# A hybrid decoder layer: plain weight copies in line with the x tiles, and half of the token tiles turned by transposing transfers

## The edit

TM, KV and the first half of QN are loaded as float32 by plain copies in SyncE's queue, placed between the x tiles, into scratch space (`raws`), and GpSimd converts them into their slots. The second half of QN is loaded by GpSimd's queue behind W1V. Tiles 8 to 15 are scaled on VectorE, which also applies the norm's gain (`gmix`, a new input), and a transposing transfer in SyncE's queue turns each into `uT`; their step C is gone. For tiles 0 to 7, step C now stands ahead of A and B of the tile two further on. The numbers of spare products change, and 16 are added ahead of the first `tm` group. The constants are queued behind the last transposing transfer.

```diff
+DIRECT = ('TM', 'KV')
+TURNED = 8
+BY_DVE = (1, 2, 3, *range(TURNED, 16))
-IDLE_MM = (8, 18, 4)
+IDLE_MM = (12, 12, 6, 4)
+IDLE_TM = 16
...
-        if i + 2 < 16:
-            order += [('A', i + 2), ('B', i + 2)]
...
-        order.append(('C', i))
+        if i < TURNED:
+            order.append(('C', i))
+        if i + 2 < 16 and i != 3:
+            order += [('A', i + 2), ('B', i + 2)]
...
+        if i == 3:
+            order += [('A', 5), ('B', 5)]
...
+        RAW_OF = [('TM', 0, 1152), ('TM', 1152, 2304)] + [('KV', 1024 * j, 1024 * j + 1024) for j in range(4)] + [('QN', 0, 2048)]
...
+        def buffer_free(w, n):
+
+            if n - 4 < TURNED:
+                w.wait_ge(turned, n - 3)
+            else:
+                w.wait_ge(ut_in[n - 4], 16)
...
+        def inputs_turned(w, tokens):
+
+            w.wait_ge(u_set, min(tokens, TURNED))
+            for i in range(TURNED, tokens):
+                w.wait_ge(ut_in[i], 16)
...
-                    w.wait_ge(slot_in[0], 16)
-                    w.wait_ge(u_set, kind[1] + 1)
+                    if kind[1] == 0:
+                        for _ in range(IDLE_TM):
+                            spare_product()
+                    w.wait_ge(weights_cast, 2)
+                    inputs_turned(w, kind[1] + 1)
...
+                    if n >= TURNED:
+                        w.wait_ge(gmix_in, 16)
+                        dve.scalar_tensor_tensor(out=xn[n % 4], in0=xs[n % NXS], scalar=rstd[:, n:n + 1], in1=gmix, op0=ALU.mult, op1=ALU.mult).then_inc(xn_by_dve, 1)
+                        continue
...
-            load('TM')
...
-            load('KV')
-
-            w.wait_ge(x_in[3], 16)
-            load('QN')
...
+            for j, (name, c0, c1) in enumerate(RAW_OF):
+                w.wait_ge(raw_in[j], 16)
+                pool.tensor_copy(out=slot_ap(STREAM.index(name))[:, c0:c1], in_=raws[j]).then_inc(weights_cast, 1)
...
                     load('W1V')
+                    load('QN')
...
+            def turn_input(i):
+                w.wait_ge(*normalised(i))
+                sp.dma_start(out=uT[:, :, token_rows(i)], in_=xn[i % 4], transpose=True).then_inc(ut_in[i], 16)
+
             x_tile(0)
             sp.dma_start(out=prm[:, :], in_=prm_d).then_inc(prm_in, 16)
             for i in range(1, NXS):
-                if i == 4:
-
-                    w.wait_ge(kv_in[0], 16)
                 x_tile(i)
+                for j in {1: (0, 1), 3: (2, 3), 4: (4, 5), 5: (6,)}.get(i, ()):
+                    name, c0, c1 = RAW_OF[j]
+                    sp.dma_start(out=raws[j], in_=wall_d[BLK[name], :, c0:c1]).then_inc(raw_in[j], 16)
             for kind, n in front:
                 if kind == 'A' and n >= NXS:
                     x_tile(n)
+                    if n == TURNED - 1:
+                        sp.dma_start(out=gmix, in_=gmix_d).then_inc(gmix_in, 16)
+                    if n - NXS >= TURNED:
+                        turn_input(n - NXS)
                 elif kind == 'consts':
+                    for i in range(16 - NXS, 16):
+                        turn_input(i)
+                    w.wait_ge(weights_cast, 7)
```

More of the change, by code:

```diff
@@ L22 @@
 NBLK = len(_names)
-PIECES = {'TM': [(0, 2304)], 'KV': [(1024 * j, 1024 * j + 1024) for j in range(4)]}
+PIECES = {'QN': [(2048, 4096)]}
+DIRECT = ('TM', 'KV')
 STREAM = ['TM', 'KV', 'QN', 'W1V', 'FOX0', 'FOX1', 'X2', 'X3', 'FOX2', 'FOX3']
@@ L53, in host_weights @@
     wall[BLK['TM'], :, 0:2304] = np.concatenate([vs, vw, gate, f_l], 1).reshape(8, 128, 288).transpose(1, 0, 2).reshape(128, 2304)
-    wall[BLK['QN']] = _std_block(q_n)
+    wall[BLK['QN']] = np.concatenate([w.reshape(8, 128, 256).transpose(1, 0, 2).reshape(128, 2048) for w in (q_n[:, :256], q_n[:, 256:])], 1)
     for p in range(4):
@@ L86, in host_weights @@
     prm[:, 176:240] = np.asarray(inp['cmp_w2_v'][0], np.float32)
-    return wall, prm, gfin, gmlp
+    gmix = np.ascontiguousarray(np.broadcast_to(np.asarray(inp['norm_mix'][0], np.float32)[None, :], (128, 1024)))
+    return wall, prm, gfin, gmlp, gmix
 def host_consts():
@@ L157 @@
 NXS = 6
-BY_DVE = (1, 2, 3)
+TURNED = 8
+BY_DVE = (1, 2, 3, *range(TURNED, 16))
 EARLY_GATES = tuple(range(1, 8))
-IDLE_MM = (8, 18, 4)
+IDLE_MM = (12, 12, 6, 4)
+IDLE_TM = 16
 MM = 0.2157
@@ L540, in build_program @@
     gfin_d = nc.dram_tensor('gfin', [128, 1024], F32, kind='ExternalInput').ap()
+    gmix_d = nc.dram_tensor('gmix', [128, 1024], F32, kind='ExternalInput').ap()
     gmlp_d = nc.dram_tensor('gmlp', [128, 1024], F32, kind='ExternalInput').ap()
@@ L589, in build_program @@
         slot_in = [sem('slot_in%d' % s) for s in range(NSLOT)]
-        kv_in = [sem('kv_in%d' % j) for j in range(4)]
+        raw_in = [sem('raw_in%d' % j) for j in range(7)]
+        weights_cast = sem('weights_cast')
         w1k_in, gmlp_in, gfin_in = sem('w1k_in'), sem('gmlp_in'), sem('gfin_in')
@@ L596, in build_program @@
         h_in = [sem('h_in%d' % i) for i in range(16)]
+        ut_in = {i: sem('ut_in%d' % i) for i in range(TURNED, 16)}
+        gmix_in = sem('gmix_in')
         vt_in = [sem('vt_in%d' % i) for i in range(16)]
@@ L661, in build_program @@
         for pos, name in enumerate(STREAM):
-            if name in BLK and name != 'KV':
+            if name in BLK and name not in DIRECT:
                 slot_loads[pos % NSLOT] += 16
@@ L725, in build_program @@
         spx, cneg, tsum, cref, r1 = (Carver(fv1_off + 512 * j).alloc([128], F32) for j in range(5))
+        gmix = Carver(pt_off).alloc([1024], F32)
         svkv = slot_ap(1).rearrange('p (j k n) -> p j k n', j=4, k=8)
         svtm = slot_ap(0)[:, 0:2304].rearrange('p (k n) -> p k n', k=8)
-        svqn = weights('QN', 8)
+        svqn = [slot_ap(2)[:, 2048 * j:2048 * j + 2048].rearrange('p (k n) -> p k n', k=8) for j in range(2)]
+        raws = [Carver(4608 * j).alloc([1152], F32) for j in range(2)]
+        raws += [Carver(32768 + 4096 * j).alloc([1024], F32) for j in range(4)]
+        raws += [Carver(16384).alloc([2048], F32)]
+        RAW_OF = [('TM', 0, 1152), ('TM', 1152, 2304)] + [('KV', 1024 * j, 1024 * j + 1024) for j in range(4)] + [('QN', 0, 2048)]
         w1s = [w.rearrange('p (i m) -> p i m', i=32) for w in (w1kb, slot_ap(STREAM.index('W1V')))]
@@ L843, in product, with spare_product @@
                 i.then_inc(sig, 1)
+            def spare_product():
+                pe.matmul(out=banks[7][:, :], lhsT=identb[:, :], rhs=identb[:, :].unsqueeze(1).to_broadcast([128, 4, 128]), start=True, stop=True)
             for step, n in front:
@@ L850, in tensor_program @@
                     for _ in range(IDLE_MM[n] if n < len(IDLE_MM) else 0):
-                        pe.matmul(out=banks[7][:, :], lhsT=identb[:, :], rhs=identb[:, :].unsqueeze(1).to_broadcast([128, 4, 128]), start=True, stop=True)
+                        spare_product()
                     w.wait_ge(*normalised(n))
@@ L862, in tensor_program @@
                 if kind[0] == 'tm':
-                    w.wait_ge(slot_in[0], 16)
-                    w.wait_ge(u_set, kind[1] + 1)
+                    if kind[1] == 0:
+                        for _ in range(IDLE_TM):
+                            spare_product()
+                    w.wait_ge(weights_cast, 2)
+                    inputs_turned(w, kind[1] + 1)
                     product(bank, 288, 8, lambda k: uT[:, k, token_rows(kind[1])], lambda k: svtm[:, k, 0:288], fronted)
                 elif kind[0] == 'kv':
-                    w.wait_ge(kv_in[kind[2]], 16)
-                    w.wait_ge(u_set, 4 * kind[1] + 4)
+                    w.wait_ge(weights_cast, 3 + kind[2])
+                    inputs_turned(w, 4 * kind[1] + 4)
                     product(bank, 512, 8, lambda k: svkv[:, kind[2], k, :], lambda k: uT[:, k, token_group(kind[1])], fronted)
                 elif kind[0] == 'qn':
-                    w.wait_ge(slot_in[2], 16)
-                    w.wait_ge(u_set, 4 * kind[2] + 4)
-                    product(bank, 512, 8, lambda k: svqn[:, k, kind[1] * 128:(kind[1] + 1) * 128], lambda k: uT[:, k, token_group(kind[2])], fronted)
+                    w.wait_ge(weights_cast, 7)
+                    inputs_turned(w, 4 * kind[2] + 4)
+                    product(bank, 512, 8, lambda k: svqn[0][:, k, kind[1] * 128:(kind[1] + 1) * 128], lambda k: uT[:, k, token_group(kind[2])], fronted)
                 elif kind[0] == 'bias':
@@ L883, in tensor_program @@
                     j = kind[1]
-                    w.wait_ge(u_set, 16)
+                    inputs_turned(w, 16)
                     w.wait_ge(front_by_act, fgroups[fat['kv', 3, j]]['act'])
@@ L1030, in fill @@
                     if kind[0] == 'qn':
-                        lhsT, rhs = svqn[:, k, (2 + kind[1]) * 128:(3 + kind[1]) * 128], uT[:, k, token_group(kind[2])]
+                        w.wait_ge(*loaded('QN'))
+                        lhsT, rhs = svqn[1][:, k, kind[1] * 128:(kind[1] + 1) * 128], uT[:, k, token_group(kind[2])]
```

(11 more changed lines are left out.)

## The program it belongs to

```python
u = rms_norm(h, norm_mix[i])                  # 2048 x 1024
parts = jnp.split(u @ w_in[i], IN_OFFSETS, axis=-1)
q_n, kc, vc, ks_, vs_, kw, vw, gate_n, q_f, k_f, v_f, f_l = parts
...
o_n = nsa_attention(q_n, *kvs, gates, ...)    # compressed, selected and window branch
o_f = forgetting_attention(q_f, k_f, v_f, f_logit)
mg = jax.nn.sigmoid(u @ w_merge_gate[i] + b_merge_gate[i])
g_a, g_b = jnp.split(mg, 2, axis=-1)
y = g_a * (o_n @ w_branch_nsa[i]) + g_b * (o_f @ w_branch_fox[i])
h = h + y @ w_out[i]
v = rms_norm(h, norm_mlp[i])
h = h + jnp.square(jax.nn.relu(v @ w_up[i])) @ w_down[i]
return rms_norm(h, norm_final)
```

## Baseline

| | before |
|---|---|
| time, median of 3 runs (lowest, highest) | 1172.41 us (1151.89, 1251.24) |
| the profiled execution: time, span | 1152.63 us, 1151.1 us |
| busy over the span: TensorE, VectorE, ScalarE, GpSimd | 98%, 54%, 53%, 6% |
| TensorE busy in 0-10, 10-20, 20-30, 30-40 us | 5.41, 3.67, 8.23, 10.00 us |
| granted TensorE clock in those four | 1.00, 0.84, 0.65, 1.00 |
| busy share of the transfer engines in those four | 0.78, 1.02, 1.06, 0.99 |
| TensorE busy in 70-80, 80-90, 90-100 us | 9.11, 8.78, 10.00 us |

### One profiled run, no edit

One profiled execution on the slowest core, in us unless ns is written; L12 is line 12 of the kernel. 1 busy time (PEld: TensorE's weight loads), 2 busy tenths in 40 slices (PEclk: granted clock), 3 DMA queues, 4 the chain that ended last, 5 costly groups with the idle time before them and its releaser, 6 DMA issues.

```text
span 1151.1 us, 25481 instructions; the slowest of 8 cores (1148.0 to 1151.1 us)
## 1 busy us (share of the span) xinstructions
PE 1122.3 (98%) x8637; PEld 605.1 (53%) x8637; DVE 622.2 (54%) x1402; ACT 612.6 (53%) x1249; POOL 72.7 (6%) x136
## 2 busy tenths in 40 slices
PE   5999999999999999999999999999999999999997
PEld 3556666676757576644444444444444444444443
DVE  2555666546434344554434576365647474747477
ACT  4757898999999999952222454312120203030355
POOL 1000232122110000000000000000000000000000
PEclk8999999999999999999999999999999999999999
DMA  9893111121120126064212335722222222222034
GB/s 202 201 178 50 26 24 30 26 46 29 31 54 15 29 46 114 2 220 110 48 26 37 64 74 102 128 37 37 37 37 38 37 37 37 37 37 37 1 128 165
DMA packets 42523, 75.28 MB, mean 65 GB/s; under 512 B 22592, under 2 KB 28480, under 8 KB 38432
## 3 DMA queue, kind: packets, MB, share of 16 engines
q0 software_dynamic: 5184, 34.15, 17.7%
q1 hardware_dynamic: 37072, 39.26, 12.3%
q10 hardware_dynamic: 144, 0.26, 0.1%
HBM read 89.38 MB, written 8.39 MB: 85 GB/s over the span
## 4 chain that ended last, share of the span: by engine, by line
PE 94%; DVE 2%; issue 1%; ACT 1%; DMA 1%; SPq 0%; DVEq 0%; ACTq 0%
PE bank L842 60%; PE bank L998 13%; PE bank L1046 10%; PE bank L1018 7%; DMA RG<-x 1%; PE bank L1001 1%; ACT RG L1220 1%; PE bank L1083 1%; PE bank L855 0%; PE bank L892 0%; DVE uT L1312 0%; ACT RG L1174 0%; DVE RG L1451 0%; PE bank L851 0%; DVE RG L1501 0%
## 5 line engine op out<-in xcount | busy, mean ns | idle before, releaser
L1220 ACT ACTIVATE RG<-bank 128x512 bf16<-128x512 f32 (+1 forms) x752 | 372.5, 599 | 21.5 <-PE bank L998 11.2
L842 PE MATMUL bank<-uT,arena 128*128 128x512 bf16 x1656 | 365.3, 379 | 0.5 <-DVE uT L1312 0.5
L842 PE MATMUL bank<-arena,RG 128*128 128x512 bf16 x1280 | 277.6, 379 | 0.0
L842 PEld LDWEIGHTS bank<-uT,arena 128*128 128x128 bf16 x1656 | 161.5, 98 | 194.2 <-issue 0.8
L998 PE MATMUL bank<-RG 100*128 100x512 bf16 (+6 forms) x816 | 246.0, 336 | 2.5 <-issue 1.5
L1260 ACT ACTIVATE RG<-bank 128x512 f32<-128x512 f32 x128 | 76.3, 597 | 305.8 <-PE bank L842 303.2
L1018 PEld LDWEIGHTS bank<-RG 128*128 128x128 bf16 x2864 | 172.1, 97 | 88.3 <-issue 4.8
L1018 PE MATMUL bank<-RG 128*128 128x65 bf16 (+1 forms) x2864 | 209.1, 194 | 2.3 <-DVE RG L1451 1.7
L842 PEld LDWEIGHTS bank<-arena,RG 128*128 128x128 bf16 x1280 | 125.2, 98 | 151.1
L1484 DVE TENSOR_TENSOR RG<-RG,bank 128x512 f32<-128x512 f32 x256 | 174.9, 686 | 46.6 <-PE bank L842 46.4
L1527 DVE TENSOR_TENSOR RG<-RG 128x512 bf16<-128x512 f32 x128 | 88.5, 693 | 131.4 <-ACT RG L1260 131.4
(11 more groups left out here) (127 smaller groups left out, 652.1 us busy)
## 6 DMA issues: line engine op xcount, KB each, us to landing
arena<-wall POOLq DMA_DIRECT2D x30, 1024.0 KB, 10.4
RG<-x SPq DMA_DIRECT2D x32, 512.0 KB, 12.0
out<-RG SPq DMA_DIRECT2D x31, 256.0 KB, 2.1
RG<-RG SPq DMA_DIRECT2D x32, 64.0 KB, 2.1
RG<-identf SPq DMA_DIRECT2D x32, 64.0 KB, 2.0
RG<-c_qx SPq DMA_DIRECT2D x8, 144.0 KB
arena<-wall POOLq DMA_DIRECT2D x4, 256.0 KB, 16.7
RG<-wall POOLq DMA_DIRECT2D x1, 1024.0 KB, 12.4
```

The source lines that it names most:

```text
L842: i = pe.matmul(out=banks[bank][:, 0:cols], lhsT=lhsT(k), rhs=rhs(k), start=k == 0, stop=k == n - 1)
L1220: act.activation(out=PT[t % NPT][:, 0:d['cols']], in_=banks[t % 4][:, 0:d['cols']], func=AF.Exp).then_inc(exped, 1)
```

## Expected

In the first 100 us TensorE sets the end once it has data, and transfers set when. Gross gain 10 to 11 us less 4 to 5 us gives net 6 us, 1152 to 1146 us; range 1137 to 1160.

## Measured

The kernel now needs 1.1% more time.

The changed kernel is slower: 1.011 times the time before, 95% interval 1.0096 to 1.0124, about 12.7 us of 1152 us. (The ratio leaves out executions in which the cores of one die ran longer at a lower clock; the plain medians, 1166.28 us and 1162.28 us, include them.) Its profiled execution took 1165.59 us, with spans of 1152.0 to 1164.0 us by core, where the cores before lay between 1148.0 and 1151.1 us.

A forecast was written before the change was run, and what follows sets the result against it.

The forecast's parts named there:

- gross gain of 10 to 11 us: Before the attention: about 5 us earlier start, 3.6 us of turns off TensorE, about 2 us fewer waits in tiles 8 to 15.
- the price of the transposing transfers: First 100 us: eight transposing transfers with the gain rows add some 13 us of transfer time, taking back 4 to 5 us.
- The 1.4 us each: Later norm: sixteen transposing transfers cost at most 23.1 us of all transfer engines, 42.8% of 54 us.
- nearly every slice: Start of the kernel to 95 us: transfer engines over 90% busy in nearly every slice.
- The head start: Front: the point TensorE reached at 41.3 us comes about 5 us earlier, held up by the query half.
- the 3.6 us for eight turns taken off TensorE: Tiles 8 to 15: eight turns leave TensorE, 0.45 us each on the chain, 3.6 us.
- The danger named: Transposing transfers mixed with compression weights land at 85 us or later; TensorE idles some 15 us, then runs slowly: 1160 us.

## Looking back

### Why the prediction was wrong

The prediction was a gain of 6 us, 1146 us, from a gross gain of 10 to 11 us less 4 to 5 us for transposing transfers that land late. The kernel became 1.1% slower, 12.7 us.

**The main cause is the eight transposing transfers.** Put into the old kernel alone they cost as much as the whole change (1.0111 of the time before, against 1.011); with all tiles turned on TensorE and only the weight copies kept, the kernel took 0.9984 of it. In the changed kernel they run beside the converting loads of the compression weights: on the slowest core they take 8.2 us from issue to landing at the median, where they take 3.1 us with no such load. That this company slows them is shown by two kernels that differ only in the tile at which converting loads are let go: the last tile's transfer landed in 11.7 to 14.8 us just behind these loads, and in 3.0 to 3.2 us ahead of them. On the slowest core TensorE waits 8.5 us for tiles, reaches the compression products 6.8 us later and loses clock.

Keeping them apart did not give the time back in the orders tried, since the loads and the attention's constants then landed late. With all converting loads held until the last tile was turned, the kernel took 1.0149 of the time before; with W1K loaded ahead of the turned tiles and the others held, 1.0085. Late loads alone, with no transposing transfer in either kernel, cost 12 us. That the stretch has no room for the eight in any order is not shown: in the first of these runs the transfer engines were 0.43 to 0.48 busy from 50 to 70 us, and in both the constants went out behind the last transposing transfer, on the slowest core from 72.3 and 74.6 us on, where the kernel before had sent them from 50.4 us on.

**A second part of the loss was no term of the prediction: a pause of TensorE inside the compression products.** On the slowest core it is 5.37 us instead of 1.22 us. It is 1.8 to 5.4 us on all eight cores, where before only the slowest had one of over 0.7 us, and at the median of the cores it is the larger part, 4.4 us: there the last group of key and value products ends 0.8 us later than before, but the attention starts 7.0 us later. TensorE waits in it for nothing that the profile shows. In kernels with the same TensorE program it comes at the same product on every core that has it. Each of the 41 pauses of over 0.7 us, in all eight kernels traced, ended 1.2 to 1.7 us after a 16 KB packet of the queue that the profile calls `instruction` had landed; on the slowest core the packet was under way from 99.03 to 100.57 us, and TensorE went on at 101.97 us. This fits a TensorE that waits for its next instructions. No run varied it, so it is argued from the times, and why the packet came late stays open.

**The step that failed was the price of the transposing transfers.** The prediction said that eight of them, with the gain rows, add some 13 us to transfers in a stretch with no free transfer time, and that 4 to 5 us of this reach the end. What reached the end is larger: between the kernel with the weight copies alone (0.9984) and the changed one (1.011) lie 14.5 us, an estimate from the two ratios, after whatever the turns taken off TensorE gave back. The 1.4 us each was read from the norm ahead of the MLP, where the transfers run alone and the transfer engines are 0.33 to 0.59 busy. Here, beside W1K, both queues together were charged with more than all sixteen engines for 14 us and moved 1.1 MB (0.82 MB in 75.1% and 0.29 MB in 51.0%). At the rates of the kernel before, 6.88 MB in 46.7 us of all engines for the converting loads and 4.06 MB in 23.1 us for the transposing transfers, that is at most 7.2 us of all engines (part of the second queue's bytes was a plain load of x); here it was 17.7 us. The prediction had noted that the stretch was full, and still took a price from a stretch that was not. Its "nearly every slice" over 90% was also loosely read: it is 28 of the 38 slices to 95 us, and the share is 0.69 from 40 to 50 us.

The page "DMA: Bandwidth & Descriptors" of the Trainium skill, section "Queues, rings and completion order", says that each engine goes round between the queues it has work for, a packet at a time. The trace agrees in so far as the two queues had about equal shares of the engines from 40 to 90 us, 52.1% and 45.9%, although one moved 4.43 MB and the other 3.01 MB; it does not show why the packets themselves took longer.

**The head start was smaller than was said.** The prediction put it at 5 us at the point that TensorE had reached at 41.3 us, held up by the first half of the query weights. That load was the limit as foreseen (its conversion ends at 32.36 us), and on the slowest core the point came at 38.8 us: 2.6 us, and 4.2 us at the median of the cores. On the slowest core TensorE had idled 2.3 us for it, and the clock stood at 0.83 from 30 to 40 us, so sixteen products took 5.30 us where they had taken 3.62 us. With the weight copies alone the last group of key and value products ends 1.65 us earlier than before on the slowest core and 3.0 us earlier at the median, and 0.16% of the time is gained.

**Of the 3.6 us for eight turns taken off TensorE little was seen.** With the loads held back, and so no converting load beside the transfers, the last group of key and value products ended at 82.2 us with the transposing transfers and at 82.1 us with all tiles turned on TensorE, on the slowest core of each run; at the median of the cores it was 81.1 us and 82.7 us, a gain of 1.6 us. Part of what went the other way shows in the trace of the changed kernel: TensorE waits 2.9 us for VectorE's eviction of tile 7, which now stands behind VectorE's scaling of tile 8 (1.28 us and a wait of 1.23 us for that tile's root).

**The danger named came in part.** As the strongest way to the other side the prediction had the transfers landing at 85 us or later beside the compression weights, TensorE idling some 15 us and then running slowly, at 1160 us. On the slowest core the last tile was there at 83.9 us, TensorE waited 8.5 us for tiles, and the kernel took 1165.6 us in the profiled run. What was missing from it is the pause inside the compression products.

What stays open: whether an order exists in which the transposing transfers, the compression weights and the constants all land in time. The last order tried, W1K ahead of the turned tiles and the rest held until the last tile was turned, left the transfer engines 0.44 busy from 60 to 70 us and 0.98 from 80 to 90 us, so the loss there is partly idle transfer time; moving the constants ahead of the tiles was not tried. The pause on the slowest core was 1.68 us with the weight copies alone and 1.25 us in that last order, but 4.07 us in the kernel with late loads and no transposing transfer, so transposing transfers are not needed for a long one.

### What to carry to other kernels

Price a transfer in the company it will have: a duration read from a stretch where it ran alone was far too low where the transfer engines were full. Before work is moved from a compute engine to the transfer engines, look at their busy share in that stretch and at what lands just in time behind it; here they were 69% to 99% busy in every ten microseconds from 30 to 90 us, and an estimated 3.6 us of TensorE work were paid for with more than 12 us. Keeping two transfers apart is no cure when the one that is held back is needed soon. Where TensorE pauses and waits for nothing, look whether a packet of the instruction queue lands just before it goes on, and compare all cores, as the slowest one can lose its time elsewhere than the others.

### What the runs showed of the hardware

One transposing transfer of a 128x1024 tile landed in 3.0 to 3.2 us with no converting load under way and in 11.7 to 14.8 us when issued just behind two of them (1 us behind on the slowest core); the two kernels differ in nothing but the tile at which those loads are released. The converting load was slower too: W1K's 1 MB took 19.9 us beside them on the slowest core, against 12.4 us in the kernel before.

A busy transfer engine says little of bytes moved: 52 GB/s at a full busy share from 50 to 60 us, 281 GB/s at a share of 0.99 in the kernel before from 30 to 40 us. The page "Advanced Engine Details and Errata" of the Trainium skill, section "DMA Advanced Topics", has transposing transfers on TRN2 as fast as plain ones. Alone, in the norm ahead of the MLP, they moved 4.06 MB in 42.8% of 54 us, 176 GB/s, against 283 GB/s for the plain queue in the front; the measurement decides.

Small constants land late among converting loads as well: of the constants of 144 KB each, those that the attention waited for, issued near 83 and 85 us behind others of their kind, landed 33.0 us and 25.7 us later in the two runs where the loads had been held.
